# Key products of the first head pair among the first value products of an eight-core encoder layer

## The edit

The weights of the first key tile leave the ring of slots for a buffer of their own and are loaded in two pieces: the 256 columns for the first two input tiles (128 KB) right behind x tile 0 and ahead of x tile 1, the rest behind x tile 7. Their key products for input tiles 0 and 1 (12 products) stand between the value products of tiles 0 and 1, after both parts of x tile 1 are made; those of tiles 2 to 7 stay behind the values. The value weights of tiles 2 and 3 come in halves, each ahead of its x tile. As banks 6 and 7 now hold keys from the start, both sums of the norm go through bank 5, one before and one inside the last value tile, and the sample values, which use that bank too, wait for the second root. The diff, with its context cut:

```diff
@@ -68,7 +68,7 @@
...
 SLOTS = EARLY + PARTS + OLD_X
-SPLIT = tuple(range(W_V, W_V + 4)) + (W_K0, W_K1, W_K1 + 1, W_K1 + 2)
+SPLIT = tuple(range(W_V, W_V + 4)) + (W_K1, W_K1 + 1, W_K1 + 2)
@@ -76,6 +76,8 @@
+FIRST_KEYS = 2
+
 WARM_UP = 9
@@ -90,7 +92,7 @@
 def slots_before(r):
-    return sum(2 if t in SPLIT else 1 for t in range(r))
+    return sum(2 if t in SPLIT else 1 for t in range(r) if t != W_K0)
@@ -99,13 +101,13 @@
-    return len([t for t in range(r + 1) if slot_of(t) == slot_of(r)])
+    return len([t for t in range(W_Q, r + 1) if slot_of(t) == slot_of(r)])
     mine = {slot_of(r)} | ({slot_of(r) + 1} if r in SPLIT else set())
-    return max(t for t in range(r) if mine & ({slot_of(t)} | ({slot_of(t) + 1} if t in SPLIT else set())))
+    return max(t for t in range(r) if t != W_K0 and mine & ({slot_of(t)} | ({slot_of(t) + 1} if t in SPLIT else set())))
@@ -171,6 +173,9 @@
...
     v_raw = [at(f"v_raw{i}", [KT * P], ("late", o + 4 * KT * U_COLS + i * SLOT)) for i in range(W_K0 - W_V)]
+    k0_at = o + 4 * KT * U_COLS + (W_K0 - W_V) * SLOT
+    k0_raw = at("k0_raw", [KT * P], ("late", k0_at))
+    k0_part = [at("k0_low", [KT * P], ("late", k0_at), F32R), at("k0_high", [KT * P], ("late", k0_at + SLOT), F32R)]
     pt = late("pt", [KEY_TILES, 2, P])
@@ -242,7 +247,9 @@
         x_in = [sem(f"x_in{k}") for k in range(KT)]
-        first_half_in, first_x_in, x_first = sem("first_half_in"), sem("first_x_in"), sem("x_first")
+        v_in = [sem(f"v_in{k}") for k in range(KT // 2)] + [sem("v_in45"), sem("v_in67")]
+        first_x_in, x_first = sem("first_x_in"), sem("x_first")
+        k0_in = [sem("k0_first_in"), sem("k0_rest_in")]
         raw_in = [sem(f"raw_in{s}") for s in range(SLOTS)]
@@ -334,10 +341,17 @@
...
                     sp.wait_ge(w_used, W_OUT)
-                elif r >= W_K0:
+                else:
                     sp.wait_ge(w_used, last_user(r) + 1)
-                to = v_raw[r - W_V] if r < W_K0 else w_raw[slot_of(r)]
-                sp.dma_start(to[:, :], w_stream[r]).then_inc(raw_in[slot_of(r)], 16)
+                sp.dma_start(w_raw[slot_of(r)][:, :], w_stream[r]).then_inc(raw_in[slot_of(r)], 16)
+
+            def load_values(k):
+                half = slice(D_ATTN * (k % 2), D_ATTN * (k % 2 + 1))
+                sp.dma_start(v_raw[k // 2][:, half], w_stream[W_V + k // 2, :, half]).then_inc(v_in[k], 16)
+
+            def load_first_keys(part):
+                some = slice(0, FIRST_KEYS * P) if part == 0 else slice(FIRST_KEYS * P, KT * P)
+                sp.dma_start(k0_raw[:, some], w_stream[W_K0, :, some]).then_inc(k0_in[part], 16)
@@ -353,19 +367,25 @@
-            sp.dma_start(v_raw[0][:, 0:D_ATTN], w_stream[W_V, :, 0:D_ATTN]).then_inc(first_half_in, 16)
+            load_values(0)
             sp.dma_start(x_raw[:, 0, 0:FIRST_X], x_t[:, 0, 0:FIRST_X]).then_inc(first_x_in, 16)
             sp.dma_start(x_raw[:, 0, FIRST_X:XC], x_t[:, 0, FIRST_X:XC]).then_inc(x_in[0], 16)
+            load_first_keys(0)
             load_x(1)
-            sp.dma_start(v_raw[0][:, D_ATTN:2 * D_ATTN], w_stream[W_V, :, D_ATTN:2 * D_ATTN]).then_inc(raw_in[0], 16)
-            for i in range(1, 4):
-                load(i)
+            load_values(1)
+            load_values(2)
+            load_x(2)
+            load_values(3)
+            load_x(3)
+            for i in range(2, 4):
+                sp.dma_start(v_raw[i][:, :], w_stream[W_V + i]).then_inc(v_in[2 + i], 16)
                 load_x(2 * i)
                 load_x(2 * i + 1)
+            load_first_keys(1)
             load_bias(0)
...
             sp.dma_start(xa[:, :, :], x_t[:, :, C_OWN:C_OWN + OWN]).then_inc(xa_in, 16)
-            for r in range(W_K0, W_Q + 3):
+            for r in range(W_Q, W_Q + 4):
                 load(r)
@@ -380,9 +400,9 @@
-            sp.wait_ge(in_mm, 1)
+            sp.wait_ge(in_mm, 2)
             sp.dma_start(p_own[:, :, :], p_t).then_inc(p_in, 16)
-            for r in range(W_Q + 3, W_K1):
+            for r in range(W_Q + 4, W_K1):
                 load(r)
@@ -453,13 +473,31 @@
...
             pe.wait_ge(const_made, 5)
+            def first_keys(k):
+
+                for c in range(2):
+                    col = slice(C_KEYS + c * HALF_KEYS, C_KEYS + (c + 1) * HALF_KEYS)
+                    mm = mm3(ps[:, 6 + c, 0:HALF_KEYS], by_k(k0_part[1])[:, k, :], by_k(k0_part[0])[:, k, :], xs[:, k, 0, col], xs[:, k, 1, col],
+                             k == 0, k == KT - 1)
+                    if k == KT - 1:
+                        mm.then_inc(w_used if c else k_mm, 1)
+
+            def input_sums(i):
+
+                pe.wait_ge(ss_sum, KT)
+                if i:
+                    pe.wait_ge(in_root, 1)
+                pe.matmul(ps[:, KEY_TILES, 0:XC // 2], ones[:, :], ss[:, i * XC // 2:(i + 1) * XC // 2], start=True, stop=True).then_inc(in_mm, 1)
+
             for k in range(KT):
+                if k == 1:
+                    pe.wait_ge(x_low, 1)
+                    pe.wait_ge(wk_low, 1)
+                    first_keys(0)
+                    pe.wait_ge(x_low, 2)
+                    first_keys(1)
                 if k == KT - 1:
-
-                    pe.wait_ge(ss_sum, KT)
-                    for i in range(2):
-                        mm = pe.matmul(ps[:, 6 + i, 0:XC // 2], ones[:, :], ss[:, i * XC // 2:(i + 1) * XC // 2], start=True, stop=True)
-                    mm.then_inc(in_mm, 1)
+                    input_sums(0)
                 s = slot_of(W_V + k // 2)
@@ -485,12 +523,15 @@
...
                     pe.matmul(ps[:, t, :], xs[:, k, 1, token_tile(t)], w_hi, start=False, stop=False)
+                if last:
+                    input_sums(1)
                 pe.wait_ge(wv_low, k + 1)
...
                 if last:
+                    pe.wait_ge(in_root, 2)
                     mm = sample_values(range(KT))
@@ -501,12 +542,9 @@
...
                 if quarter == 0:
-                    pe.wait_ge(wk_low, j + 1)
+                    pe.wait_ge(wk_low, j + 2)
                 if half == 0:
-                    if j == 0:
-                        pe.wait_ge(in_root, 2)
-                    else:
-                        pe.wait_ge(k_t, 2 * (j - 1) + c + 1)
+                    pe.wait_ge(k_t, 2 * (j - 1) + c + 1)
                 col = slice(C_KEYS + c * HALF_KEYS, C_KEYS + (c + 1) * HALF_KEYS)
@@ -520,8 +558,9 @@
-            for quarter in range(4):
-                keys(0, quarter)
+            pe.wait_ge(wk_low, 2)
+            for k in range(FIRST_KEYS, KT):
+                first_keys(k)
@@ -807,12 +846,17 @@
+            def split_first_keys(part):
+                some = slice(0, FIRST_KEYS * P) if part == 0 else slice(FIRST_KEYS * P, KT * P)
+                act.wait_ge(k0_in[part], 16)
+                copy(k0_part[1][:, some], k0_raw[:, some]).then_inc(wk_high, 1)
+
             act.wait_ge(vec_in, 16)
...
                 def split_values():
-                    act.wait_ge(raw_in[slot_of(r)], 16)
+                    act.wait_ge(v_in[k] if k < 4 else v_in[2 + k // 2], 16)
                     copy(w_part[slot_of(r) + 1][:, half], v_raw[k // 2][:, half]).then_inc(wv_high, 1)
@@ -824,6 +868,8 @@
...
                 times(xs[:, k, 0, lo:XC], x_raw[:, k, lo:XC], vec[:, G_PRE, k:k + 1]).then_inc(x_high, 1)
+                if k == 0:
+                    split_first_keys(0)
                 if k == 1:
@@ -836,11 +882,11 @@
-            split_keys(0)
-
-            act.wait_ge(in_mm, 1)
+            split_first_keys(1)
+
             for i in range(2):
-                root(rb[:, i * XC // 2:(i + 1) * XC // 2], ps[:, 6 + i, 0:XC // 2]).then_inc(in_root, 1)
+                act.wait_ge(in_mm, i + 1)
+                root(rb[:, i * XC // 2:(i + 1) * XC // 2], ps[:, KEY_TILES, 0:XC // 2]).then_inc(in_root, 1)
@@ -968,6 +1014,11 @@
+            def split_first_keys(part):
+                some = slice(0, FIRST_KEYS * P) if part == 0 else slice(FIRST_KEYS * P, KT * P)
+                dve.wait_ge(wk_high, part + 1)
+                sub(k0_part[0][:, some], k0_raw[:, some], k0_part[1][:, some]).then_inc(wk_low, 1)
+
             dve.wait_ge(vec_in, 16)
@@ -980,7 +1031,7 @@
...
                     s = slot_of(W_V)
-                    dve.wait_ge(first_half_in, 16)
+                    dve.wait_ge(v_in[0], 16)
                     dve.tensor_copy(w_part[s + 1][:, 0:D_ATTN], v_raw[0][:, 0:D_ATTN]).then_inc(wv_first_high, 1)
@@ -989,7 +1040,9 @@
...
                 gained_low(xs[:, k, 1, lo:XC], x_raw[:, k, lo:XC], vec[:, G_PRE, k:k + 1], xs[:, k, 0, lo:XC]).then_inc(x_low, 1)
-                if k:
+                if k == 0:
+                    split_first_keys(0)
+                else:
                     split_values()
@@ -998,10 +1051,10 @@
...
                 s = slot_of(k_tile(j))
-                dve.wait_ge(wk_high, j + 1)
+                dve.wait_ge(wk_high, j + 2)
                 sub(w_part[s][:, :], w_raw[s][:, :], w_part[s + 1][:, :]).then_inc(wk_low, 1)
```

(2 more changed lines are left out.)

## The computation

```python
h = rmsnorm(x, g_mix_pre)
qkvu = jnp.einsum("btd,de->bte", h, w_in)      # (1024 + 32, 1024) x (1024, 2048), float32
q, k, v, u = four 512-column parts of qkvu
attn = band_attention(q, k, v, ...)            # own chunk of 64 frames + 8 previous chunks, 8 heads of 64
pool = multiscale_pool(u, ...)
x = x + rmsnorm(concat(attn, pool) @ w_out, g_mix_post)
x = x + rmsnorm(square(relu(rmsnorm(x, g_ff_pre) @ w_ff1)) @ w_ff2, g_ff_post)
x = x + rmsnorm(sigmoid(x @ w_ple_gate) * (p @ w_ple), g_ple_post)
```

## The kernel as it stood

| what | value |
|---|---|
| median of three runs (lowest to highest) | 268.0 us (266.52 to 288.92) |
| the profiled execution's own time; span of its slowest core | 269.32 us; 267.4 us |
| spans of the 8 cores | 262.8 to 267.4 us |
| TensorE busy / its weight loads | 257.5 us (96%) / 243.5 us (91%) |
| VectorE / ScalarE / GpSimd busy | 81.0 / 65.8 / 27.0 us |
| chain that ended last | TensorE 92%, DMA 2% |
| DMA | 61.87 MB, mean 231 GB/s |

### Its profile

How to read it: one execution, slowest core, us unless ns; L and a number is a source line. 1 busy time by engine, 2 the same in 40 slices (tenths; PEclk the granted TensorE clock), 3 DMA queues, 4 the chain that set the end, 5 groups by cost and what they waited for, 6 DMA issues and landing times.

```text
span 267.4 us, 4846 instructions; the slowest of 8 cores (262.8 to 267.4 us)
## 1 busy us (share of the span) xinstructions
PE 257.5 (96%) x2097; PEld 243.5 (91%) x2097; DVE 81.0 (30%) x178; ACT 65.8 (25%) x127; POOL 27.0 (10%) x44
## 2 busy tenths in 40 slices
PE   6799999999999999999999999999999999999993
PEld 5588879999989888999999999999999999998981
DVE  0799435014525335017214111110000000206154
ACT  2796125013323335233003111101000000004141
POOL 2362000000820000021700000000000000001000
PEclk9999999999999999999999999999999999999999
DMA  6998389885644638999999999999999992000002
GB/s 123 329 303 260 145 267 302 282 267 165 188 122 148 187 95 265 295 328 338 348 337 350 311 310 322 339 333 360 338 311 298 328 374 99 4 0 2 0 0 81
DMA packets 21812, 61.87 MB, mean 231 GB/s; under 512 B 4096, under 2 KB 6400, under 8 KB 21536
## 3 DMA queue, kind: packets, MB, share of 16 engines
q1 hardware_dynamic: 21504, 61.41, 71.6%
q10 hardware_dynamic: 288, 0.16, 0.2%
HBM read 60.30 MB, written 1.26 MB: 230 GB/s over the span
## 4 chain that ended last, share of the span: by engine, by line
PE 92%; DMA 2%; DVE 1%; ACT 1%; POOL 1%; issue 0%; POOLq 0%; SPq 0%; DVEq 0%; ACTq 0%
PE ps L643 33%; PE ps L770 22%; PE ps L520 6%; PE ps L427 4%; PE ps L429 4%; PE ps L428 4%; PE ps L483 4%; PE ps L487 3%; PE ps L490 3%; DMA x_raw<-x_t 2%; PE ps L549 2%; PE ps L579 2%; PE ps L564 2%; PE ps L708 1%; PE ps L448 1%; DVE yg L962 1%
## 5 line engine op out<-in xcount | busy, mean ns | idle before, releaser
L643 PE MATMUL ps<-xg,w_raw 128*128 128x132 f32 x512 | 58.0, 276 | 0.2 <-DVE xg L962 0.2
L643 PEld LDWEIGHTS ps<-xg,w_raw 128*128 128x128 f32 x512 | 57.7, 190 | 0.4 <-DVE xg L962 0.4
L770 PE MATMUL ps<-hid,w_raw 128*128 128x132 f32 x512 | 57.8, 276 | 0.0
L770 PEld LDWEIGHTS ps<-hid,w_raw 128*128 128x128 f32 x512 | 57.7, 190 | 0.0
L427 PE MATMUL ps<-xs,w_part 128*128 128x336 f32 x64 | 21.2, 331 | 0.0
L429 PE MATMUL ps<-xs,w_part 128*128 128x336 f32 x64 | 20.3, 317 | 0.0
L428 PE MATMUL ps<-xs,w_part 128*128 128x336 f32 x64 | 20.2, 316 | 0.0
L909 ACT ACTIVATE sq<-ps 128x396 f32<-128x396 f32 (+1 forms) x8 | 3.1, 391 | 61.3 <-PE ps L770 55.4
L1155 DVE SCALAR_TENSOR_TENSOR hr<-ps,rf 128x264 f32<-128x264 f32 x16 | 6.7, 431 | 35.5 <-PE ps L643 35.3
L520 PE MATMUL ps<-xg_own,w_raw 128*128 128x132 f32 (+1 forms) x128 | 16.3, 289 | 0.0
L520 PEld LDWEIGHTS ps<-xg_own,w_raw 128*128 128x128 f32 x128 | 16.2, 190 | 0.0
(11 more groups left out here) (139 smaller groups left out, 290.1 us busy)
## 6 DMA issues: line engine op xcount, KB each, us to landing
w_raw<-w_stream SPq DMA_DIRECT2D x94, 512.0 KB, 14.0
bias<-bias_p SPq DMA_DIRECT2D x8, 320.0 KB, 3.5
x_raw<-x_t SPq DMA_DIRECT2D x7, 346.0 KB, 10.5
v_raw<-w_stream SPq DMA_DIRECT2D x3, 512.0 KB, 9.9
kc<-cache_k SPq DMA_DIRECT2D x1, 1024.0 KB, 8.1
vc<-cache_v SPq DMA_DIRECT2D x1, 1024.0 KB, 11.1
xa<-x_t SPq DMA_DIRECT2D x1, 528.0 KB, 14.6
v_raw<-w_stream SPq DMA_DIRECT2D x2, 256.0 KB, 6.9
```

The lines of the kernel that those rows point to most:

```text
L643: mm = pe.matmul(out, w[:, k, :], right(k), start=(first and k == ks[0]), stop=(last and k == ks[-1]), skip_group_check=shared)
L770: mm = pe.matmul(out_at(1, m), w[:, k, :], hid[:, f, :], start=(f == 0), stop=(f == FT - 1))
```

## Timing with the edit

Change in run time: +3.5%.

The changed kernel takes 1.035 times as long as the kernel before (95% interval 1.030 to 1.040), where no change was forecast. Its runs took 275.9 to 277.1 us, those of the kernel before beside them 266.1 to 268.0 us; its profiled execution took 275.9 us (before: 269.32). Executions of either kernel in which some cores had a granted clock of 0.9 or less (287.7 us and more) are left out of every comparison here, and with them the plain medians over all executions (290.88 and 278.06 us).

A forecast was written before the change was run, and what follows sets the result against it. The prediction took TensorE to bound the kernel. A value-stage gain of about 0.5 us on some cores, none on core 6, and little cost elsewhere summed to 0 to 0.5 us off 268.0: 267.5 us, range 265.6 to 269.2.

The forecast's parts named there:

- no change: Whole kernel: 267.5 us predicted against 268.0 before, with a 92% chance of landing within 2%.
- the start: First loads and first products: the change does nothing for it, also on core 6, whose first product started at 8.58 us.
- the value stage: Between value products of input tiles 0 and 1: gap of 0.8 in place of 1.32 us, gaining about 0.5 on some cores.
- the norm's sums: Norm, both sums in one bank: cost little, as five value products (1.2 us) cover the second root.
- the keys' last copies: Behind the values: these copies come later, but queries and pooling inputs cover them.
- The way to the slow side: First loads: the additional early transfer disturbs them, more cores start late and wait for x tile 1's low part; about 273.5 us.
- bound by TensorE: Whole kernel: TensorE bounds it and no product is removed, so gain can come only where TensorE idled between value tiles 0 and 1.

## Review

### Why the prediction of no change was wrong

- **Main cause.** The first key tile left the ring of 8 weight slots, and two slots fewer shifted the numbering of all tiles behind it. The output weight loads then waited for key tiles whose products come later. The attention bias loads stand behind them in SyncE's order: on one of the slowest cores the first of them were issued at 73.4 us and not at 65.5, and a bias took a median of 7.3 us to land and not 3.6. TensorE waited 6.5 us there for what depends on the biases and lost up to 5.1 us more at the lower clock. With the old slot numbers put back in the changed kernel the ratio to the kernel before was 0.9988 (0.9944 to 1.0033). With only the later waits put into the kernel before it was 1.0357 (1.0261 to 1.0453), against 1.0348 for the change.
- **The step that failed.** The prediction held that the change "moves 12 of the 48 key products of the first pair forward", and nothing else that counts: it looked at the start, the value stage, the norm's sums and the keys' last copies, and summed them to 0 to 0.5 us off. What the change does behind the queries stood in that sum at nothing, without a reason: the lines of the diff on slots and last users do not occur in it. In its place the runs showed a loss of 3.5%, all of it from the later waits on ring slots. Working out each slot's last user would have shown the wait: for the first output weight tile it went from a pooling-input tile, done at 61 us, to a key tile, done at 70 us.
- **The way to the slow side** that it named was a disturbed start and a wait for the low part of x tile 1, with 273.5 us. The direction came out, by luck, as the mechanism is another; the size, 2.1% over the 268.0 us before, is below the 3.5% measured. The start was not disturbed: in the changed kernel all cores began their value products between 5.13 and 5.77 us, and the core that began at 8.58 us in the profile before had no counterpart. A wait for the low part of x tile 1 was there, of 0.3 to 1.2 us on three of the cores.
- **Borne out in size: the value stage gains some tenths.** The prediction had a gap of 1.32 us before input tile 1 shrink to 0.8 us, a gain of about 0.5 us on some cores. With the old slot numbers put back, the gap before the key products of tile 1 was 0.96 us on one core and 0.8 us on another, and the other six had none. The first query product, which closes the stage, came at a median over the eight cores of 44.8 to 45.0 us in the three profiles with the moved key products, and of 45.4 and 45.7 us in the two without them. Single cores scatter more than that (44.6 to 46.4 us in the changed kernel), and in the whole kernel the gain can't be told from zero: with the old slot numbers put back the ratio's interval spans 0.994 to 1.003. The reading that the other parts (sums in one bank, later copies of the keys) cost next to nothing also held.
- **Right: bound by TensorE.** TensorE is busy 96% of the time before, so its new waits went nearly in full into the span: 6.5 us of them and up to 5.1 us of low clock stand against 10.6 us on the core that grew from 263.3 to 273.9 us. That made the estimate of the gain small, and should have made the search for new waits wide: a bound of 0.5 us on the gain said nothing on the loss.

What stays open is why four cores grew by 8.5 to 10.6 us and three others by only 0.9 to 2.3 (the fourth, which had started late before, got shorter). In the profile of the changed kernel the four long cores had 5.8 to 6.5 us of new waits in attention and biases that took a median of 6.9 to 7.3 us to land; the four short ones had 1.4 to 2.4 us and 5.2 to 5.5 us (before, 3.5 to 4.3 us on all eight). Only the long ones fell to the lower clock in attention. Which cores are long changes from run to run: core 3 took 264.6 us in this one and 274.9 us in another, core 1 273.9 and 265.1 us. What decides it wasn't tried.

### What to carry to other kernels

Whenever a tile leaves or enters a ring of buffers, write down for every later tile the last user of its slot before and after, with the time at which that user is done; the numbering shifts for all of them. Then read the loading engine's program as a queue: a load that waits delays everything behind it, so what is needed first must not stand behind a load that is needed later but waits longer. Moving the bias loads ahead of the output weight loads made the kernel indifferent to the turned ring (ratio 0.9964, interval 0.9916 to 1.0012, against 1.0348 without it).

### What the runs showed of the hardware

A short wait of TensorE can cost up to about twice its length. In the changed kernel a gap of 1.95 us was followed by 6 us at a mean granted clock of (0.55 + 0.89) / 2 = 0.72, and one of 2.92 us by 9 us at (0.60 + 0.50 + 0.77) / 3 = 0.62. That lacks up to 1.7 and 3.4 us to full clock, beside the gaps themselves.

Not every gap does this. A gap of 1.60 us on the same core left the clock at 1.00, and so did gaps of 0.92 to 1.82 us on other cores of this run. In the kernel before with only the later waits, gaps of 1.95 us on one core and of 2.32 us on another also left it at 1.00, while one of 2.41 us was followed by the lower level. So the length of a gap alone doesn't tell which way it goes. In the changed kernel's profile the same late loads made a core of 264.6 us and one of 273.9 us out of cores that took 263.7 and 263.3 us before, and the slowest decides.

The attention biases took longer to land with large loads issued just ahead of them. The same 320 KB bias took a median of 3.5 to 4.3 us on the eight cores before, 5.2 to 7.3 us in the changed kernel, closer behind two weight loads of 512 KB, and 3.1 to 3.8 us when it was put ahead of them. No run changed that distance alone.
